# Turning x as it lands and norming it later; finishing x by tokens behind the experts and turning it once

### What does this kernel compute?

```python
h = rms_norm(x, g_mix)                  # x * rsqrt(mean(x^2) + eps) * g
proj = h @ w_in                         # 8 heads x 6 pieces of 128 columns, and 16 columns of decays
...                                     # chunk gate, conv, gated delta rule, out projection
x = x + concat([out_a, out_b]) @ w_out
h2 = rms_norm(x, g_ffn)
x = x + hier_moe(h2, ...)               # 32 experts, top 2 of a group
gate = sigmoid(rms_norm(x, g_ple) @ w_ple_gate)     # 2048 x 2048
x = x + (p @ w_ple) * gate
y = rms_norm(x, g_final)
```

### What was edited?

At the start x is turned by tokens as each tile lands (tile 0, the sample tile, tile 1), and VectorE evicts it with the gain alone into `mixT`. The first three projection pieces read `mixT`, and VectorE multiplies their results by the inverse (`piece_scaled`); it also scales `mixT` into `hT` for all that follows. The three products that spread the inverse stand inside the first piece. The sample tile is loaded ahead of prompt tile 1, and the large constants behind the first weight piece. Behind the experts, `rows_turned` and the second product of the last pair's rows are gone: the combine adds to x by tokens, the sample rows after half of it, and the finished x is turned once, eight columns before the gate product and eight inside its first quarter, evicted by ScalarE and, from column 9 on, every other one by VectorE. Some semaphores are merged.

```diff
+FIRST_SCALED = 3
+def on_vector(k):
+    return k >= 8 and k % 2 == 1
...
 # sync: loads
-            for t in range(2):
-                sp.dma_start(x[:, t, :], ...).then_inc(ld[f"ld_x{t}"], 16)
+            sp.dma_start(x[:, 0, :], x_prompt[:, 0, :]).then_inc(ld["ld_x0"], 16)
             sp.dma_start(x[0:SAMPLE, 2, :], ...).then_inc(ld["ld_x2"], 16)
-            sp.dma_start(cst[:, P:], d["consts"][:, P:]).then_inc(ld["ld_const"], 16)
+            sp.dma_start(x[:, 1, :], x_prompt[:, 1, :]).then_inc(ld["ld_x1"], 16)
             for s in range(PIECES):
                 load_piece(s, piece_col[s])
+                if s == 0:
+                    sp.dma_start(cst[:, P:], d["consts"][:, P:]).then_inc(ld["ld_const"], 16)
...
 # tensor: front
+            for g in range(4):
+                x_transposes(0, g, 2 + g)
             pe.wait_ge(ld["ld_conv"], 16 * 4)
             tr(ps[:, 1, 0:96], cwr[:, :], 96)
             tr(ps[:, 1, 96:96 + 3 * KT], grow[:, :], 3 * KT).then_inc(dec["prep_mm"], 1)
+            pe.wait_ge(ld["ld_x2"], 16)
+            for k in range(KT):
+                last = tr(ps[:, 6, k * SAMPLE:(k + 1) * SAMPLE], x[0:SAMPLE, 2, k * P:(k + 1) * P], SAMPLE)
+            last.then_inc(norm["tile_T"], 1)
+            pe.wait_ge(ld["ld_x1"], 16)
+            for g in range(4):
+                if g:
+                    pe.wait_ge(norm["tile_out_v"], g)
+                x_transposes(1, g, (7, 2, 3, 4)[g])
...
-                        if self.first and i == 0:
-                            pe.wait_ge(norm["tile_out_v"], k + 1)
-                        last = mm(ps[:, s % 2, 0:TOK], slot(s)[:, k * P:(k + 1) * P], hT[:, k, :], ...)
+                        rows = hT
+                        if self.first and k % 4 == 0:
+                            if i == 0:
+                                pe.wait_ge(norm["tile_out_v"], 5 + k // 4 + 1)
+                            if i == FIRST_SCALED:
+                                pe.wait_ge(norm["h_out"], k // 4 + 1)
+                        if self.first and i < FIRST_SCALED:
+                            rows = mixT
+                        last = mm(ps[:, s % 2, 0:TOK], slot(s)[:, k * P:(k + 1) * P], rows[:, k, :], ...)
...
-            gemm.go(2 * KT)
+            gemm.go(KT // 2)
+            pe.wait_ge(ld["ld_const"], 16)
+            pe.wait_ge(norm["hnorm"], 3)
+            for t in range(2):
+                mm(ps[:, 5, t * P:(t + 1) * P], C("ones"), T1[:, t, :])
+            mm(ps[:, 5, PROMPT:TOK], C("ones", SAMPLE), T1s[0:SAMPLE, :]).then_inc(dec["prep_mm"], 1)
+            gemm.go(KT // 2 + 2 * KT)
...
 # vector: front
-            for k in range(KT):
-                hidden_out(k)
+            scaled(0)
+            scaled(1)
+            piece_scaled(0)
+            scaled(2)
+            scaled(3)
+            for s in range(1, FIRST_SCALED):
+                piece_scaled(s)
...
 # tensor: last pair and behind it
-                    elif not more:
-                        rows_turned(r, j - 1)
...
+                    if not more and n == 1:
+                        pe.wait_ge(M["y_a"], snap(n0 * 2 + 2))
+                        pe.wait_ge(M["y_v"], snap(n0 * 2 + 2))
+                        pe.wait_ge(M["add"], snap(n0 * 9 + 2))
+                        sample_rows(4)
+                if more:
+                    pe.wait_ge(M["add"], snap(n0 * 9 + 3))
+                    sample_rows(5)
+                else:
+                    pe.wait_ge(M["add"], snap(n0 * 9 + 6))
...
+            def x_turned(ks):
+                for k in ks:
+                    if k >= 3:
+                        gx_ready(k - 3)
+                    for t, (off, n) in enumerate(TILES):
+                        last = tr(ps[:, 5 + k % 3, off:off + n], x[0:n, t, k * P:(k + 1) * P], n)
+                    last.then_inc(F["xt_mm"], 1)
+
+            x_turned(range(0, 8))
             pe.wait_ge(M["add"], pe.snap(rounds * (PAIRS * 9)))
-            for k in range(KT):
-                if k >= 3:
-                    pe.wait_ge(F["gx"], k - 2)
-                mm(ps[:, (4, 6, 7)[k % 3], 0:TOK], yx[:, k * P:(k + 1) * P], wpT[:, :]).then_inc(F["xs_mm"], 1)
...
                     if q == 0:
-                        pe.wait_ge(F["gx"], k + 1)
+                        if k == 4:
+                            x_turned(range(8, 12))
+                            pe.wait_ge(M["add"], pe.snap(rounds * (PAIRS * 9) + 1))
+                            x_turned(range(12, 16))
+                        gx_ready(k)
...
 # scalar, behind the experts
+            for k in range(KT):
+                if not on_vector(k):
+                    act.wait_ge(F["xt_mm"], k + 1)
+                    f(gx[:, k, :], ps[:, 5 + k % 3, 0:TOK], scale=gT[:, 2, k:k + 1]).then_inc(F["gx_a"], 1)
             act.wait_ge(M["moe_v"], 1)
...
 # vector: new helpers of the front
+            def x_turned_out(done, t, g, bank):
+                v.wait_ge(norm["tile_T"], done)
+                tt(mixT[:, 4 * g:4 * g + 4, t * P:(t + 1) * P], ps[:, bank, :].rearrange("p (k n) -> p k n", k=4),
+                   gains(4 * g, 4, P), ALU.mult).then_inc(norm["tile_out_v"], 1)
+            def scaled(g):
+                tt(hT[:, 4 * g:4 * g + 4, :], mixT[:, 4 * g:4 * g + 4, :], qg.unsqueeze(1).to_broadcast([P, 4, TOK]),
+                   ALU.mult).then_inc(norm["h_out"], 1)
+            def piece_scaled(s):
+                bank = ps[:, s % 2, :]
+                v.wait_ge(piece_mm, s + 1)
+                tt(raw[:, s, PAD:S_AT], bank[:, 0:PROMPT], qg[:, 0:PROMPT], ALU.mult)
+                tt(raw[:, s, S_AT:RAW]..., bank[:, PROMPT:TOK]..., qg[:, PROMPT:TOK]..., ALU.mult).then_inc(piece_ev, 1)
```

More of the change, by code:

```diff
@@ L1 @@
+import itertools
 from contextlib import ExitStack
@@ L103, in tail_slot, with gx_count @@
     return (MOE_SLOT + c % TAIL_SLOTS) % SLOTS
+def on_vector(k):
+    return k >= 8 and k % 2 == 1
+def gx_count(k):
+    return len([i for i in range(k + 1) if on_vector(i) == on_vector(k)])
 class Chain:
@@ L317, in trunk @@
         outs = sem("outs")
-        norm = sems("ss_zero", "rstd", "hnorm", "tile_T", "tile_out_v", "tile_out_a")
+        norm = sems("ss_zero", "rstd", "hnorm", "h_out", "tile_T", "tile_out_v")
         dec = sems("prep_mm", "prep_v", "prep_a", "abT_r")
-        E = sems("st_ld", "w_ld", "s0_ld", "st_T", "st_in", "vaT_T", "conv_r", "cs_r", "cs_T",
+        E = sems("st_ld", "w_ld", "s0_ld", "in_T", "st_in", "conv_r", "cs_r",
                  "cs_cp", "cs_st", "va_st", "s2_st", "sn_st", "qkv_r", "sq_r", "ss_mm", "qk_r", "tok_mm", "dd_r", "D_r",
@@ L336, in trunk @@
                  "h0", "h1", "xT_T", "xT_v", "xT_a", "y_mm", "y_v", "y_a", "c", "add", "used", "rank_r", "go", "moe_v")
-        F = sems("p_in", "wp_in", "pp_mm", "pp_r", "pp_st0", "pp_st1", "pp_in", "xs_mm", "gx", "gate_used", "gate_mm", "sig_r", "x_new",
-                 "y0_r", "y1_r", "gf_in")
+        F = sems("p_in", "wp_in", "pp_mm", "pp_r", "pp_st0", "pp_st1", "pp_in", "xt_mm", "gx_a", "gx_v", "gate_used", "gate_mm", "sig_r", "x_new",
+                 "y0_r", "y1_r")
         w_in = d["w_in"].rearrange("l (k p) n -> p (l k) n", p=P)
@@ L364, in _ @@
             sp.dma_start(cst[:, 0:P], d["consts"][:, 0:P]).then_inc(ld["ld_x0"], 16)
-            for t in range(2):
-                sp.dma_start(x[:, t, :], d["x_prompt"].rearrange("b (t p) n -> p (b t) n", p=P)[:, t, :]
-                             ).then_inc(ld[f"ld_x{t}"], 16)
+            x_prompt = d["x_prompt"].rearrange("b (t p) n -> p (b t) n", p=P)
+            sp.dma_start(x[:, 0, :], x_prompt[:, 0, :]).then_inc(ld["ld_x0"], 16)
             sp.dma_start(x[0:SAMPLE, 2, :], d["x_sample"].rearrange("b l n -> (b l) n")).then_inc(ld["ld_x2"], 16)
-            sp.dma_start(cst[:, P:], d["consts"][:, P:]).then_inc(ld["ld_const"], 16)
+            sp.dma_start(x[:, 1, :], x_prompt[:, 1, :]).then_inc(ld["ld_x1"], 16)
             def load_piece(s, col):
@@ L396, in _ @@
                 load_piece(s, piece_col[s])
-            sp.wait_ge(norm["tile_T"], KT)
+                if s == 0:
+                    sp.dma_start(cst[:, P:], d["consts"][:, P:]).then_inc(ld["ld_const"], 16)
+            sp.wait_ge(norm["rstd"], 1)
             load_state([s * WIDTH for s in range(3)])
@@ L547, in _ @@
                     sp.dma_start(gfin, d["g_final"].rearrange("(a n) -> a n", a=1).to_broadcast([P, D_MODEL])
-                                 ).then_inc(F["gf_in"], 16)
-            sp.wait_ge(F["xs_mm"], KT)
+                                 ).then_inc(F["pp_in"], 16)
+            sp.wait_ge(F["xt_mm"], KT)
             sp.wait_ge(F["pp_st0"], 16 * 8)
@@ L604, in tr, with x_transposes @@
                 return pe.transpose(out, in_, C("ident", n, n))
[L606 to L610, removed]
+            def x_transposes(t, g, bank):
+                for i in range(4):
+                    k = 4 * g + i
+                    last = tr(ps[:, bank, i * P:(i + 1) * P], x[:, t, k * P:(k + 1) * P], P)
```

(127 more changed lines are left out.)

### What does the profiler show before the change?

One profiled execution on the slowest core, in us unless ns is written; L12 is line 12 of the kernel. 1 busy time (PEld: TensorE's weight loads), 2 busy tenths in 40 slices (PEclk: granted clock), 3 DMA queues, 4 the chain that ended last, 5 costly groups with the idle time before them and its releaser, 6 DMA issues.

```text
span 1863.3 us, 22551 instructions
## 1 busy us (share of the span) xinstructions
PE 1765.1 (95%) x7924; PEld 901.0 (48%) x7924; DVE 544.0 (29%) x1693; ACT 387.5 (21%) x914; POOL 19.5 (1%) x37
## 2 busy tenths in 40 slices
PE   7999999999999999999999999999999999999998
PEld 5777777777765334333333333333333333334333
DVE  2434443443542002123213231223213231224113
ACT  1423533542441113201111001001111001003003
POOL 0000000000000000000000000000000000000000
PEclk9999999999999999999999999999999999999999
DMA  9443543442431924799999999999999999999401
GB/s 265 112 116 87 147 127 99 130 136 82 113 125 61 363 92 164 303 426 428 427 427 427 427 427 428 428 426 428 427 427 427 426 425 427 425 424 348 161 23 51
DMA packets 209631, 522.38 MB, mean 280 GB/s; under 512 B 18801, under 2 KB 139625, under 8 KB 158193
## 3 DMA queue, kind: packets, MB, share of 16 engines
q1 hardware_dynamic: 199328, 516.29, 71.0%
q0 software_dynamic: 2304, 4.86, 0.7%
q10 hardware_dynamic: 7968, 0.83, 0.3%
HBM read 521.58 MB, written 12.28 MB: 287 GB/s over the span
## 4 chain that ended last, share of the span: by engine, by line
PE 75%; DMA 18%; DVE 4%; ACT 2%; issue 1%; SPq 0%; DVEq 0%; ACTq 0%
PE ps L601 71%; DMA ring<-in_w_down_dram 17%; PE ps L604 3%; DVE ring L1726 1%; ACT ring L1238 1%; DVE hb L1853 1%; PE ps L1110 0%; DMA x<-in_x_prompt_dram 0%; DVE ring L1722 0%; ACT hb L1238 0%; SPq L496 0%; DMA pp_rows<-hb 0%; PE ps L757 0%; PE ps L761 0%; DVE mixT L1861 0%
## 5 line engine op out<-in xcount | busy, mean ns | idle before, releaser
L601 PE MATMUL ps<-ring,hT 128*64 128x512 f32 x2048 | 457.0, 596 | 25.0 <-DMA ring<-in_w_up_dram 25.0
L601 PE MATMUL ps<-hT,ring 128*128 128x288 f32 x1536 | 409.6, 414 | 0.0
L601 PE MATMUL ps<-ring,mixT 128*64 128x512 f32 (+2 forms) x1408 | 365.4, 598 | 35.5 <-DMA ring<-in_w_down_dram 25.4
L601 PEld LDWEIGHTS ps<-hT,ring 128*128 128x128 f32 x1536 | 283.5, 192 | 72.1 <-issue 1.9
L601 PEld LDWEIGHTS ps<-ring,hT 128*64 128x64 f32 x2048 | 145.7, 137 | 307.9 <-issue 305.2
L601 PEld LDWEIGHTS ps<-ring,mixT 128*64 128x64 f32 (+2 forms) x1408 | 124.7, 144 | 239.8 <-issue 238.1
L601 PE MATMUL ps<-ring,hb 128*128 128x512 f32 (+2 forms) x448 | 140.2, 554 | 0.0
L601 PE MATMUL ps<-mixT,wpT 128*128 128x512 f32 (+1 forms) x384 | 130.1, 601 | 0.0
L1238 ACT ACTIVATE hT<-ps 128x512 f32<-128x512 f32 (+1 forms) x76 | 37.5, 494 | 321.9 <-PE ps L601 236.4
L601 PEld LDWEIGHTS ps<-ring,hb 128*128 128x128 f32 (+2 forms) x448 | 59.8, 166 | 81.3 <-issue 78.5
L2044 DVE TENSOR_TENSOR x<-x,ps 128x512 f32<-128x512 f32 x128 | 87.9, 687 | 24.8 <-PE ps L601 23.2
(11 more groups left out here) (252 smaller groups left out, 1095.1 us busy)
## 6 DMA issues: line engine op xcount, KB each, us to landing
ring<-in_w_gate_dram SPq DMA_DIRECT2D x128, 1024.0 KB, 22.5
ring<-in_w_up_dram SPq DMA_DIRECT2D x128, 1024.0 KB, 24.4
ring<-in_w_down_dram SPq DMA_DIRECT2D x128, 1024.0 KB, 21.9
ring<-in_w_in_dram SPq DMA_DIRECT2D x48, 1024.0 KB, 5.5
ring<-in_w_out_dram SPq DMA_DIRECT2D x16, 1024.0 KB, 11.0
ring<-in_w_ple_gate_dram SPq DMA_DIRECT2D x16, 1024.0 KB, 13.3
hb<-in_state_delta_dram SPq DMA_DIRECT2D x8, 512.0 KB, 5.3
out_dram<-hb SPq DMA_DIRECT2D x8, 512.0 KB, 4.1
```

The source lines that it names most:

```text
L601: return pe.matmul(out, lhsT, rhs, start=start, stop=stop)
```

### How long did it take before?

| | |
|---|---|
| median of 3 runs | 1865.09 us (1864.04 to 1865.33) |
| profiled execution, its own time | 1865.12 us |
| its span in the trace | 1863.3 us |
| TensorE matmul busy | 1765.1 us (95%) |
| TensorE weight loads | 901.0 us (48%) |
| VectorE busy | 544.0 us (29%) |
| ScalarE busy | 387.5 us (21%) |
| mean granted TensorE clock | 0.994 |
| chain that ended last | TensorE 75%, DMA 18%, VectorE 4%, ScalarE 2%, issue 1% |

### What happened to the run time?

New time over old: 0.9913, so faster.

The kernel after takes 1848.97 us as the median of 4 runs (1848.32 to 1849.24), before 1865.21 us (1864.04 to 1866.19): ratio 0.9913, 95% interval 0.9895 to 0.993. The profiled execution took 1848.32 us, its span is 1846.5 us.

A forecast was written before the change was run, and what follows sets the result against it. TensorE was taken to bound both places changed, with only the expert stage at its weight stream's pace. Front 6 us plus back 4 us (1.6 + 2.6) summed to 10 us: 1855 us, range 1849 to 1860.

The forecast's parts named there:

- the sum for the front: Kernel start: first projection at 26.33 us, less transposes ending near 18.5 and 1.75 us of inverse products, gains 6 us.
- That TensorE bounds both places, and that a saving at the front goes through to the end: Start and end: TensorE bounds both; heads have hardly a gap, and the expert weight stream starts when TensorE frees slots.
- They end near 18.5 us: Start: 48 transposes as x lands, 0.26 us per full one, some 10.5 us plus small ones and waiting.
- The three products still cost TensorE 1.75 us: Start: the inverse's three products move into the first projection piece and still cost TensorE 1.75 us.
- The scaling that VectorE takes over hides: First projection pieces: VectorE's scaling hides behind pieces of about 9 us (18.11 us for two).
- Leaving the transposes out of the last pair is worth only 1.6 us: Last expert pair: sixteen transpose groups mostly filled waits for weights; TensorE at 1698.3 us, weights due at 1696.7.
- 17.4 us from the combine to the gate products: Behind the experts: combine 8.13 us, 16 transpose groups 8.8, waiting 0.5, in place of 20.0 us; gain 2.6 us.
- The slower way that was named: First two pieces: TensorE's slow start lasts through both at half speed, costs some 13 us, gives 1868 us; slower 0.04.

The follow-up runs named there:

- the front alone: Kernel after with the last pair, the second product of its rows and the gate products put back as before: 1852.16 us against 1864.59 us, ratio 0.9932.
- the back alone: Kernel before with only the code behind the experts as after, finished x turned once: 1860.89 us, ratio 0.9981.

### Why the direction was right and the size was not

The change takes 16.2 us off (1865.21 to 1848.97 us), and the main cause is the front: with the front of the change alone the kernel took 1852.16 us against 1864.59, 12.4 us less, with its back alone 1860.89 us, 3.7 us less. At the front the first projection piece no longer waits for the inverse root mean square: its first product starts at 14.77 us in place of 26.33. TensorE has two rates, 1.2 and 2.4 GHz, and it also came to the higher one sooner, at about 10 us in place of 31 us in the two traces.

The step of the prediction that failed is the sum for the front, 26.33 - 18.5 - 1.75 = 6 us, where the traces show 13.0 us. All three of its terms were too dear: the first product starts 3.7 us before the forecast 18.5 us, the products of the inverse cost 0.9 us less than 1.75, and the first three pieces, whose time was left as it was, take 2.35 us less: 7 us more than the 6 that were forecast.

- **That TensorE bounds both places, and that a saving at the front goes through to the end:** right. The first head runs 13.0 us earlier, and the weight stream of the experts starts as much earlier as TensorE frees its slots: the last down weights of the last pair but one came 10.92 us earlier, which is the front less what the last head lost.
- **"They end near 18.5 us", the 48 transposes of x:** the largest miss. They were priced at 0.26 us for a full one, the 1.54 us of six divided by six. But that row ends with the end of the last one; in the kernel before too, full ones issued one behind the other start 0.213 us apart. From landing to first product the kernel after took 7.99 us, the forecast 18.5 - 6.3 = 12.2. In the traced execution with the front alone, where all but the last three transposes ran at the lower rate, it was 9.07 us. So some 3 of these 4 us were plain mis-sizing of the interval and of waits, and about 1 us was TensorE's rate.
- **"The three products still cost TensorE 1.75 us", and the first pieces as long as before:** the terms that failed for a reason not seen. The prediction did note that the first piece takes 10.4 us and the second 7.7, but used this only as a way to lose time. It is a cost of the old order. The kernel before, with nothing but products of zeros put into TensorE's gaps from 1 us to 17 us, took 1859.47 us against 1864.52: 5.1 us for the rate alone. In the kernel after the products of the inverse cost 0.87 us and the first three pieces 23.55 us in place of 25.9, which with the 1.1 us of the transposes is 0.9 + 2.35 + 1.1 = 4.3 us of the 13. By subtraction the other 8.7 us are the new order itself.
- **"The scaling that VectorE takes over hides":** right. The three pieces scaled by VectorE run without a gap in TensorE's timeline from 14.77 to 39.19 us.
- **"Leaving the transposes out of the last pair is worth only 1.6 us":** the mechanism was right, the weights set the pace there, and the size was off: 2.7 us were gained up to the combine (13.64 - 10.92). The last weights came 1684.55 - 1625.66 = 58.89 us behind those of the pair before, not one period of 60.12 us; why this last period is shorter was not looked into.
- **"17.4 us from the combine to the gate products":** measured 1712.99 - 1688.13 - 8.06 for the columns already done = 16.8 us, no waiting where 0.5 us had been allowed: 3.1 us gained by the end (16.77 - 13.64), 2.6 forecast. Part of what went is a fall of the clock: before, TensorE waited 2.16 us there for VectorE, and then stood at half the clock (stretch, its us, busy us and records of TensorE, granted clock as a share of full, DMA share, GB/s):

```profile
1714.00:1716.00 2.00, 2.00 (x5) 0.50 1.07 416
1716.00:1718.00 2.00, 2.00 (x7) 0.69 1.04 424
1718.00:1720.00 2.00, 2.00 (x10) 1.00 0.61 251
```

- **The slower way that was named, a slow start that lasts longer because the work comes earlier:** it went the other way. The slow start ended earlier: at about 10 us in the trace after and at about 16 us in the one with the front alone, against 31 us before.
- **Not foreseen:** 2.6 us were lost in the last head, where TensorE waits 3.7 us for ScalarE and its clock then stood at half for 10.2 in place of 6.8 us. The kernel with the back alone, whose head code is that of before, lost as much (2.66 us), the one with the front alone did not (0.13 us). So the earlier front does not bring it by itself; it was seen only with the new back, in one trace of each kernel. Why the stretch at half clock is longer there stays open; it was not tried to fill that wait.

### What carries over to other kernels?

Ahead of the first long stretch of matmuls, count what TensorE's slow rate costs and whether the order of work leaves TensorE idle between the first landing and there: here, with idle gaps of 0.8 to 3 us in the first 18 us, products of zeros in those gaps and ahead of the landing won 5.1 us without any other change, and 16 products that left gaps open won nothing. A wait that is off the data's path (a norm's inverse, a scale per row) can be moved behind a linear product and multiplied in at the eviction. Take the cost of an instruction in a run of its kind from start to start (0.213 us at the lower rate here), not from a short group's span divided by its count (0.26 us).

### What did the runs show of the hardware?

TensorE has two rates in these traces, and what it did before bears on which one it has. In the kernel before it worked on and off from 6.3 us and without a longer gap from 17.7 us, and still had the lower rate until about 31 us. In the kernel after, at work from 6.78 us without a gap, full transposes started 0.213 us apart up to 9.8 us and 0.109 us apart from there on. With the front alone, the same instructions, again without a gap, kept the lower rate up to 16.3 us. In both, nothing but transposes stood ahead of the rise. So work without gaps came to the full rate sooner in both than in the kernel before, but how soon differed between two executions of the same front. The Trainium skill, TensorE: Matmul & The Clock Gate, section What's actually happening, says that "the default state is throttled, and activity releases the throttle". The traces agree: every kernel began at the lower rate, and products of zeros were enough to end it earlier (the first two pieces took 15.79 us in place of 18.11).

The granted clock of the profile did not show the slow start: it gives 1.00 from the start of the kernel before, at 8 records in 3 us, which in another trace stand under 0.50. The number of records of one kind in a stretch is the safer reading there.

A wait of 1.10 us ahead of the transposes, behind an earlier gap, was followed by a granted clock of 0.50 for some 10 us in the kernel before with 16 products of zeros put in (14 records of transposes in 20 to 23 us, 12 in 23 to 26), although TensorE is shown busy all that time. With 27 products of zeros put in, a wait of 1.86 us ahead of the products of the inverse was not: the transposes behind it still ran at the full rate (5.46 us in place of 8.67). So the length of one wait does not tell whether the rate falls, and busy time in the trace is no proof that the full rate will be kept.
